# Layer norms: square sums during the last tiles, mean and variance by columns, centring chunk by chunk

### What does this kernel compute?

```python
def _layer_norm(x, g, b):
    mu = jnp.mean(xf, axis=-1, keepdims=True)
    var = jnp.mean(jnp.square(xf - mu), axis=-1, keepdims=True)
    y = (xf - mu) * lax.rsqrt(var + LN_EPS) * g + b

for i in range(DEPTH):
    mix = retention(...) if i % 2 == 0 else dilated_attention(...)
    x = _layer_norm(DEEPNORM_ALPHA * x + mix, ln_gain[i, 0], ln_bias[i, 0])
    x = _layer_norm(DEEPNORM_ALPHA * x + swiglu_ffn(x, ...), ln_gain[i, 1], ln_bias[i, 1])
```

### What does the change do?

The squares are no longer of the centred state. While the last tiles finish, ScalarE squares each updated chunk of hT (`act_ln_square`: chunk 0 into the second half of acc, called spread, the others into two sq buffers in turn), and GpSimd adds them into spread beside its sums (chunks 1 to 6). `act_deep_out`, `act_ffn` and `act_mix_out` call it behind their splits. With chunk 0 ScalarE also takes the root of a constant, which loads the Sqrt table there. TensorE sums acc, spread, the last chunk and its squares into columns (means, stat); ScalarE squares the mean, VectorE subtracts it from the mean square and clamps at zero, ScalarE takes the root, and in the first and third norm loads the Silu table behind it. The mean over partitions is multiplied once for the centring, which VectorE now does chunk by chunk inside the scaling loop, with the low part of a chunk behind the scaling of the next. Of the three fillers one is left, of four matmuls.

```diff
+            e.wait_ge(k.scalar, ("square", "ln", which, kk))
+            if kk > 1:
+                e.wait_ge(k.pooled, ("spread", which, kk - 1))
+            e.tensor_tensor(k.spread, k.spread, k.sq[:, kk % 2, 0:T], ALU.add).then_inc(k.pooled, ("spread", which, kk))
...
-def act_deep_out(e, s):
+def act_deep_out(e, s, after):
     for c in range(KC // 2):
         act_split(e, (s, c, 0))
         act_split(e, (s, c, KC))
+        after(e, 1, 2 * c)
+        after(e, 1, 2 * c + 1)
...
 def pe_layer_norm(e, which):
     k = e.k
-    bank = e.bank(("mean", which), k.vector, ("centred", which, KC - 2))
-    stat = e.bank(("ln_stat", which), k.scalar, ("std", ("ln", which)))
+    bank = e.bank(("mean", which), k.vector, ("centred", which, KC - 1))
+    means = e.bank(("ln_means", which), k.scalar, ("mean_squared", which))
+    stat = e.bank(("ln_stat", which), k.vector, ("varied", which))
     rows = e.bank(("ln_rows", which), k.vector, ("scaled", "ln", which, KC - 1), hold=True)
+    tokens = [slice(tb * P, (tb + 1) * P) for tb in range(TB)]
     e.wait_ge(k.pooled, ("total", which, KC - 2))
     e.wait_ge(k.pooled, "mean")
+    for tb in range(TB):
+        e.matmul(means[:, tb:tb + 1], k.acc[:, tokens[tb]], k.mean[:, 0:1], tb == 0, False, loose=True)
+    e.wait_ge(k.pooled, ("spread", which, KC - 2))
+    for tb in range(TB):
+        e.matmul(stat[:, tb:tb + 1], k.spread[:, tokens[tb]], k.mean[:, 0:1], tb == 0, False, loose=True)
+    e.wait_ge(k.vector, ("h", LN_STAGES[which], 1, KC - 1))
+    for tb in range(TB):
+        mm = e.matmul(means[:, tb:tb + 1], k.hT[:, KC - 1, tokens[tb]], k.mean[:, 0:1], False, True, loose=True)
+    mm.then_inc(k.product, ("mean_column", which))
+    e.wait_ge(k.scalar, ("square", "ln", which, KC - 1))
+    for tb in range(TB):
+        mm = e.matmul(stat[:, tb:tb + 1], k.sq[:, (KC - 1) % 2, tokens[tb]], k.mean[:, 0:1], False, True, loose=True)
+    mm.then_inc(k.product, ("square_column", which))
     e.matmul(bank[:, 0:T], k.mean, k.acc[:, 0:T], True, False)
-    e.wait_ge(k.vector, ("h", LN_STAGES[which], 1, KC - 1))
     e.matmul(bank[:, 0:T], k.mean, k.hT[:, KC - 1, 0:T], False, True).then_inc(k.product, ("mean", which))
-    pe_keep_busy(e, 6)
...
-    pe_keep_busy(e, 6)
     pe_rows(e, TB, [rows[:, tb * P:(tb + 1) * P] for tb in range(TB)])
     if which < 3:
-        pe_keep_busy(e, 6)
+        pe_keep_busy(e, 4)
     e.release(("ln_rows", which))
 
+def act_ln_square(e, which, kk):
+    k = e.k
+    if kk == 0:
+        e.activation(k.rs[:, 8:9], k.eps[:, 1:2], ACT.Sqrt).then_inc(k.scalar, ("root_table", which))
+    e.wait_ge(k.vector, ("h", LN_STAGES[which], 1, kk))
+    if kk == 0 and which:
+        e.wait_ge(k.product, ("square_column", which - 1))
+    if kk >= 3:
+        e.wait_ge(k.pooled, ("spread", which, kk - 2))
+    out = k.sq[:, kk % 2, 0:T] if kk else k.spread
+    e.activation(out, k.hT[:, kk, 0:T], ACT.Square).then_inc(k.scalar, ("square", "ln", which, kk))
 
 def act_layer_norm(e, which, split=True):
...
+    e.wait_ge(k.product, ("mean_column", which))
+    e.activation(k.rs[:, 0:TB], k.out_of(("ln_means", which))[:, 0:TB], ACT.Square).then_inc(k.scalar, ("mean_squared", which))
+    e.wait_ge(k.vector, ("clamped", which))
+    e.activation(k.rs[:, 6:6 + TB], k.rs[:, 4:4 + TB], ACT.Sqrt, bias=k.eps[:, 1:2]).then_inc(k.scalar, ("std", ("ln", which)))
+    if which in (0, 2):
+        e.activation(k.rs[:, 8:9], k.eps[:, 1:2], ACT.Silu).then_inc(k.scalar, ("silu_table", which))
...
 def dve_layer_norm(e, which, split=True):
     k = e.k
+    stat = k.out_of(("ln_stat", which))
+    e.wait_ge(k.product, ("square_column", which))
+    e.wait_ge(k.scalar, ("mean_squared", which))
+    e.tensor_tensor(k.rs[:, 2:2 + TB], stat[:, 0:TB], k.rs[:, 0:TB], ALU.subtract).then_inc(k.vector, ("varied", which))
+    e.wait_ge(k.vector, ("varied", which))
+    e.tensor_scalar(k.rs[:, 4:4 + TB], k.rs[:, 2:2 + TB], 0.0, ALU.max).then_inc(k.vector, ("clamped", which))
+    dve_diags(e, ("ln", which), TB, k.rs[:, 6:6 + TB])
...
+    centred(0)
+    e.wait_ge(k.product, ("row", e.diags - 1))
+    scaled(0)
+    for kk in range(1, KC):
+        centred(kk)
+        scaled(kk)
         if split:
+            low(kk - 1)
+    if split:
+        low(KC - 1)
```

More of the change, by code:

```diff
@@ L622, in act_std, with dve_diags @@
                  bias=k.eps[:, 0:1] if eps == EPS_RMS else k.eps[:, 1:2]).then_inc(k.scalar, ("std", name))
-def dve_diags(e, name, ncol):
+def dve_diags(e, name, ncol, std=None):
     k = e.k
     e.wait_ge(k.scalar, ("std", name))
-    e.reciprocal(k.rs2[:, 0:ncol], k.rs[:, 0:ncol]).then_inc(k.vector, ("rstd", name))
+    e.reciprocal(k.rs2[:, 0:ncol], k.rs[:, 0:ncol] if std is None else std).then_inc(k.vector, ("rstd", name))
     e.wait_ge(k.vector, ("rstd", name))
@@ L1054, in dve_layer_norm @@
     k = e.k
-    e.wait_ge(k.product, ("mean", which))
[L1056 to L1063, removed]
+    stat = k.out_of(("ln_stat", which))
@@ new lines, in dve_layer_norm @@
+    e.wait_ge(k.product, ("square_column", which))
[4 more added lines that the diff above has]
+    dve_diags(e, ("ln", which), TB, k.rs[:, 6:6 + TB])
+    rows = k.out_of(("ln_rows", which))
+    e.wait_ge(k.product, ("mean", which))
@@ L1064, in dve_layer_norm, with centred, scaled @@
+    mean = k.out_of(("mean", which))[:, 0:T]
+    def centred(kk):
+        e.tensor_tensor(k.hT[:, kk, 0:T], k.hT[:, kk, 0:T], mean, ALU.subtract).then_inc(k.vector, ("centred", which, kk))
+    def scaled(kk):
         gain = k.small("ln_gain", which * KC + kk, which * KC + kk + 1)
-        bias = k.small("ln_bias", which * KC + kk, which * KC + kk + 1)
         if kk >= 2:
+            e.wait_ge(k.pooled if split else k.scalar, ("normed", which, kk - 2))
             if split:
-                e.wait_ge(k.pooled, ("normed", which, kk - 2))
@@ L1069, in dve_layer_norm, with low @@
                 e.wait_ge(k.vector, (("ln", which), "lo", kk - 2))
-            else:
-                e.wait_ge(k.scalar, ("normed", which, kk - 2))
+        e.wait_ge(k.vector, ("centred", which, kk))
         e.scalar_tensor_tensor(k.tmp[:, kk % 2, 0:T], k.hT[:, kk, 0:T], gain, rows[:, 0:T], ALU.mult, ALU.mult).then_inc(
             k.vector, ("scaled", "ln", which, kk))
+    def low(kk):
+        bias = k.small("ln_bias", which * KC + kk, which * KC + kk + 1)
+        e.wait_ge(k.scalar, (("ln", which), "hi", kk))
+        e.scalar_tensor_tensor(k.x2.lo[:, kk, 0:T], k.tmp[:, kk % 2, 0:T], bias, k.x2.hi[:, kk, 0:T].bitcast(F32),
+                               ALU.add, ALU.subtract).then_inc(k.vector, (("ln", which), "lo", kk))
@@ L2892, in act_program, with squares, after @@
     act_retention(e)
-    act_deep_out(e, "ret_out")
+    def squares(which):
+        def after(e, half, kk):
+            if half == 1:
+                act_ln_square(e, which, kk)
+        return after
+    act_deep_out(e, "ret_out", squares(0))
     for l in range(2):
@@ L2896, in act_program @@
             act_dilated(e)
-            act_mix_out(e, "att_out", lambda e: None, lambda e, half, kk: None)
+            act_mix_out(e, "att_out", lambda e: None, squares(2))
         act_layer_norm(e, 2 * l)
-        act_ffn(e, f"c{l}", T, lambda e: None, lambda e: None, lambda e, half, kk: None)
+        act_ffn(e, f"c{l}", T, lambda e: None, lambda e: None, squares(2 * l + 1))
         act_layer_norm(e, 2 * l + 1, split=l == 0)
@@ L3020, in build @@
         k.acc = k.place("acc", TEMPS, [P, 2 * T])
+        k.spread = k.acc[:, T:2 * T]
         k.sq = k.place("sq", TEMPS + 2048, [P, 2, 2 * T])
```

3 lines of the change are left out of this document (removed).

### What does the profiler show before the change?

One profiled execution on the slowest core, in us unless ns is written; L12 is line 12 of the kernel. 1 busy time (PEld: TensorE's weight loads), 2 busy tenths in 40 slices (PEclk: granted clock), 3 DMA queues, 4 the chain that ended last, 5 costly groups with the idle time before them and its releaser, 6 DMA issues.

```text
span 2716.9 us, 40657 instructions
## 1 busy us (share of the span) xinstructions
PE 2654.0 (98%) x17616; PEld 2349.3 (86%) x17616; DVE 1488.7 (55%) x1979; ACT 1029.0 (38%) x1349; POOL 183.6 (7%) x174
## 2 busy tenths in 40 slices
PE   6999999989999999999999999999999999999998
PEld 4888888878888878888887899999999999989998
DVE  5665654656555556543355655564555543565554
ACT  3322223633222233222243543444544344454443
POOL 0000000110000010000010000010010010243000
PEclk9999999999999999999999999999999999999999
DMA  7545445124444454342351366554545546662552
GB/s 254 185 146 175 146 151 165 42 68 156 150 144 155 142 184 140 124 155 76 103 184 48 108 213 192 174 177 144 177 137 186 160 159 196 186 148 94 162 190 83
DMA packets 376082, 406.01 MB, mean 149 GB/s; under 512 B 7264, under 2 KB 352176, under 8 KB 375904
## 3 DMA queue, kind: packets, MB, share of 16 engines
q1 hardware_dynamic: 375904, 403.40, 46.3%
HBM read 402.25 MB, written 1.12 MB: 148 GB/s over the span
## 4 chain that ended last, share of the span: by engine, by line
PE 90%; DVE 4%; ACT 3%; issue 1%; DMA 1%; POOL 0%; SPq 0%; ACTq 0%; DVEq 0%
PE bank L97 90%; DVE w_lo L108 2%; ACT w_hi L104 1%; PE bank L100 1%; ACT x_hi L104 1%; DVE tmp L116 1%; DMA ident<-in_ident 0%; DVE df_sc L125 0%; ACT df_e L105 0%; DVE hT L116 0%; DMA w_raw<-in_ada_w 0%; DVE x_lo L116 0%; ACT at_pT L104 0%; ACT sq L104 0%; POOL acc L108 0%
## 5 line engine op out<-in xcount | busy, mean ns | idle before, releaser
L108 DVE TENSOR_TENSOR w_lo<-w_raw,w_hi 128x2048 fp32r<-128x2048 f32 (+2 forms) x331 | 698.4, 2113 | 769.2 <-ACT w_hi L104 768.6
L97 PE MATMUL bank<-x_hi,w_hi 128*128 128x256 f32 (+1 forms) x3000 | 987.1, 329 | 8.3 <-DVE w_lo L108 6.1
L97 PE MATMUL bank<-x_hi,w_lo 128*128 128x256 f32 (+1 forms) x3000 | 977.5, 326 | 0.0
L97 PE MATMUL bank<-x_lo,w_hi 128*128 128x256 f32 (+1 forms) x3000 | 973.4, 326 | 0.0
L104 ACT ACTIVATE w_hi<-w_raw 128x2048 fp32r<-128x2048 f32 (+2 forms) x331 | 578.0, 1750 | 418.4 <-PE bank L97 266.0
L97 PEld LDWEIGHTS bank<-x_hi,w_hi 128*128 128x128 f32 x3000 | 571.4, 190 | 70.2 <-issue 21.7
L97 PEld LDWEIGHTS bank<-x_hi,w_lo 128*128 128x128 f32 x3000 | 571.4, 190 | 47.5
L97 PEld LDWEIGHTS bank<-x_lo,w_hi 128*128 128x128 f32 x3000 | 570.2, 191 | 47.0 <-issue 0.7
L97 PE MATMUL bank<-hid_hi,w_hi 128*128 128x512 f32 (+1 forms) x1056 | 356.6, 338 | 0.0
L97 PE MATMUL bank<-hid_hi,w_lo 128*128 128x512 f32 (+1 forms) x1056 | 355.0, 336 | 0.0
L97 PE MATMUL bank<-hid_lo,w_hi 128*128 128x512 f32 (+1 forms) x1056 | 354.9, 336 | 0.0
(11 more groups left out here) (265 smaller groups left out, 2371.9 us busy)
## 6 DMA issues: line engine op xcount, KB each, us to landing
w_raw<-in_ffn_w_in SPq DMA_DIRECT2D x88, 1024.0 KB, 5.8
w_raw<-in_ada_w SPq DMA_DIRECT2D x72, 1024.0 KB, 7.9
w_raw<-in_ffn_w_up SPq DMA_DIRECT2D x44, 1024.0 KB, 5.1
w_raw<-in_attn_w_in SPq DMA_DIRECT2D x36, 1024.0 KB, 5.1
w_raw<-in_ffn_w_out SPq DMA_DIRECT2D x32, 768.0 KB, 4.7
w_raw<-in_ret_w_in SPq DMA_DIRECT2D x24, 1024.0 KB, 5.3
w_raw<-in_ffn_w_out SPq DMA_DIRECT2D x32, 640.0 KB, 4.1
w_raw<-in_odd_w_in SPq DMA_DIRECT2D x12, 1024.0 KB, 5.2
```

Source lines behind the costliest of these rows:

```text
L97: return Issued(self.eng and self.eng.matmul(out, lhsT, rhs, start=start, stop=stop, skip_group_check=loose))
L108: return Issued(self.eng and self.eng.tensor_tensor(out, a, b, op))
```

### How long did it take before?

| | |
|---|---|
| time, median of 3 runs | 2722.44 us (2717.23 to 2722.69) |
| the profiled execution | 2718.68 us, span 2716.9 us |
| TensorE busy | 2654.0 us, 98% |
| VectorE busy | 1488.7 us, 55% |
| ScalarE busy | 1029.0 us, 38% |
| GpSimd busy | 183.6 us, 7% |
| transfers | 406.01 MB, mean 149 GB/s |
| granted clock of TensorE, mean | 0.99 |

### What was expected?

TensorE is busy nearly all of the span, so only its waits or fillers can give time. Norms of -0.6, 0, +4.8 and -2.0 sum to +2.2; from the runs' mean of 2720.3, 2722 us was predicted, range 2712 to 2731.

### Faster or slower?

About level: a run takes 0.25% more time than it did.

The changed kernel takes 2726.31 us (median of 12 runs, 2724.36 to 2728.03), the kernel before 2719.70 beside it (12 runs, 2716.89 to 2727.63). The ratio is 1.0025, 95% interval [1.0017, 1.0033]: 6.6 us slower, a little more than the 5.4 us that the prediction took as the bound for no change. The forecast was no measurable change at 2722; the time lies inside its range of 2712 to 2731, but a slowdown clear of the noise was not forecast. The profiled execution took 2724.36 (span 2722.5).

A forecast was written before the change was run, and what follows sets the result against it.

The forecast's parts named there:

- the product is held by the mean's bank: First three norms: the product's fourth bank is freed only by chunk 7's centring; TensorE starts 8.4 after first scaled chunk, not 1.17.
- the rival in which it isn't held: Products behind the first three norms start 1.17 after the first scaled chunk; -19, about 2701 us; chance 0.10.
- the first (0.0 instead of -0.6): First norm: head -5.5, later third weight unit +5.9, clock loss gone in return -1.0; sum -0.6 us.
- the last (-1.2 instead of -2.0): Last norm: head -4.4 and chunk loop +2.4; sum -2.0 us.
- The heads: Last residual update to first scaled chunk: about 4.0 us in first and last norm, 6.3 second, some 6.5 third.
- heads of 4 to 6: Sign of being right: in the norms, 4 to 6 us; heads keeping over 7 us would show it wrong.
- The chunk loop: VectorE's centring, scaled and low take 1.25 us a chunk; in the last norm 0.85, its loop 5.95.
- The clock: Products behind the first three norms: slow clock after TensorE's standstill charged 1.5 us each (0 to 2.9).
- that rival: Clock stays low through most of each held product: 2.9 instead of 1.5 each, +4.2, 2726.5 us; chance 0.20.
- The third norm: Squares delay the attention's splits: last update 3.2 late, first scaled chunk 1.1 earlier, +5.9 behind it; sum +4.8 us.
- the rival had priced it at 4.8: ScalarE's squares don't push the attention's splits: third norm 0 instead of +4.8, about 2717.5 us; chance 0.09.
- The second norm: Head -5.5 and later third unit +5.9 give +0.4, taken as 0 for some recovery of the clock.

The follow-up runs named there:

- the first two experiments: Against the changed kernel: PSUM banks taken as means, stat, mean, rows, 2699.47 us; bank order kept, centring ahead of the loop in the first three norms, 2700.63 us.
- Both kernels with the waits moved: Changed kernel with scaled's other waits ahead of the centring (GpSimd's) or implied by its wait, 2722.37 us; or all behind the wait for the centring, 2722.98 us.
- the one with the early centring: Changed kernel, same bank order, with centring in four pairs ahead of the chunk loop in the first three norms: 2700.63 us.
- The run by pairs: Changed kernel, in the last norm alone the mean is taken off two chunks at a time, a pair ahead of the scaling: 2724.57 us.
- two orders: Changed kernel, attention's output stage: ScalarE's due splits ahead of the first four squares, 2725.92 us; two squares, one split, two squares, other splits, last squares, 2723.61 us.

### Why was the prediction wrong?

The mechanism was right: the product is held by the mean's bank, the first two experiments show it, and the rival in which it isn't held came out where it was put (forecast 2701, measured 2699.5 with the hold taken away). Sizes were off, enough to turn no measurable change into a slowdown. Forecast: +2.2 in sum; measured: +6.6. By norms, from trace to trace, the missing 4.4 is 0.6 in the first (0.0 instead of -0.6), 1.8 in the second, 1.3 in the third (+6.1 instead of +4.8) and 0.8 in the last (-1.2 instead of -2.0). (In the rival just named, -6.3 for the second norm should be -7.1 by its own terms; its sum is then 2700.)

- *The heads* were right: 4.08 and, in the last norm, 3.82 (forecast 4.0). The second norm's, from TensorE's first column to the first scaled chunk, took 2191.22 - 2184.88 = 6.34 (6.3); the third's, from the last update, 6.97 (some 6.5). These two lie above the "heads of 4 to 6" that the prediction named as a sign of being right, but its own sums had put them there. The table loads and the squares of the other stages cost nothing, as forecast.
- *The chunk loop is the step that failed*: "1.25 us a chunk". It was 1.34, 0.92 instead of 0.85 in the last norm. I had summed the starts of three instructions from rows in which scaled waits for nothing just computed, and added 0.03 to hand over; that the change puts scaled directly behind the instruction it needs, with other waits in between, had no price. TensorE starts 9.0 after the first scaled chunk instead of 8.4, three times, and the last loop takes 6.69 instead of 5.95: 2.5 of the missing 4.4 in the prediction's own terms.

  Both kernels with the waits moved run the loop at 1.24, start at 8.5 (forecast 8.4), and take 2722.4 and 2723.0: +2.7 and +2.9 on the kernel before, no measurable change. So the order of the waits alone is worth 3.3 to 3.9. The part of it that the rows show directly is 2.3: 0.5 at each of three starts and 0.77 in the last loop (6.69 from its first scaled chunk to its last in the change, 5.92 in both). Of this 0.77, 0.35 comes from one wait of the last scaled chunk that the view puts down to ScalarE. Both runs are free of it, but so is the one with the early centring, whose last norm is that of the change (6.34); so it is not shown to hang on the order. The rest goes with the clock: the third norm's head is 5.3 and 5.5 in these two instead of 7.0, its columns having met a granted clock of 0.74 and 0.70 instead of 0.50. The run by pairs, whose loop in the first three norms is that of the change, has 6.8 and 0.52. How the order of the waits gets there is not shown.
- *The clock* was charged 1.5 a product; it took 1.4, 2.3 and 2.2. This is the second term that was too small: the 96 matmuls take 40.6 in the three products together instead of 39.0, 1.6 of the missing 4.4. The mean, 2.0, stays short of the 2.6 from which that rival decided. That its time, 2726.5, is the measured one is luck: it needed 4.2 from the clock. That this loss goes with the loop is not shown: with a start at 8.5 the three products lose 1.9, 1.5 and 2.7 in one run and 1.7, 1.2 and 2.5 in the other, 6.1 and 5.4 in sum, against 5.9 in the change and 6.6 in the run by pairs, both with a start at 9.0.
- *The third norm.* TensorE's wait for the fourth output unit was 0.71 (forecast 0.5 to 1.0), the last update 2.5 late (3.2), the first scaled chunk 1.3 earlier than before when counted from the first update (1.1). That undoing the squares' place wins less was not foreseen: the rival had priced it at 4.8, and two orders gave 0.4 and 2.7, because GpSimd's sums then come last.
- *The second norm* was forecast at +0.4 and rounded to nothing, for a recovery of the clock that did not come (the granted clock was 0.50 in its head and 0.55 behind it): from its last update to the fourth unit it lost 35.59 - 33.76 = 1.8.

What stays open: why a wait placed ahead costs that much, why the third norm's columns meet a faster clock when the waits are moved, and how much of the clock's loss goes with the length of the standstill alone; the heads of the second and third norm vary by up to 1.7 between kernels that don't differ there, with the clock that the columns meet.

### What carries over to other kernels?

When an edit adds or moves the last reader of a buffer that is taken in turn, count who gets that buffer next, and when that one wants it: here the reorder of one line was worth 27 us. When a loop gets an instruction whose result the next one needs at once, look at the order of the waits in front of it, and price the loop by a row in which such a pair stands.

### What was not expected of the hardware?

- On VectorE, in these loops, a wait that has been met before costs 0.07 (one) to 0.10 us (two) in each turn if it stands ahead of the wait for the instruction just issued on the same engine (0.52 and 0.55 from start to start instead of 0.45), and nothing behind it.
- A 0.73 us add on GpSimd that starts while a VectorE split runs (two inputs in SBUF) takes 2.5 to 2.8, to some 0.6 behind the split's end; the splits that met adds took up to 2.8 instead of 2.29. The Trainium skill ("SBUF — State Buffer", Who interferes with whom) says that such a VectorE instruction and a GpSimd one that reads SBUF shut each other out; by that rule, the trace agrees: the add pays what is left of the split.
